# Cross attention with its scores and its weighing as three products of rounded and rest parts

## What was changed

Queries, keys, values and turned probabilities of cross attention are kept as rounded part and rest. ScalarE copies each new query tile to `xq_hi` and VectorE subtracts to `xq_lo`; the tile itself is now staged in one of two buffers (`stage`). Keys and values are split once per layer, in four pieces of 128x1024 each (`memory_halves`). ScalarE's copy of a turned tile writes `pxT_hi`, and VectorE, as the first thing of the following step, writes `pxT_lo` (L1595 of the changed kernel). The scores are three products for each of two feature tiles. The weighing is done for two steps at a time, 256 columns wide, three products for each of two key blocks and two feature tiles, after the odd step, and waits for `pxT_lo` of both.

The core of the diff (declarations of semaphores left out):

```diff
             ex_sb = sb("ex_sb", [P, 4, MEM], scope=scope)
-            pxT_sb = sb("pxT_sb", [P, 2, MEM], scope=scope)
+            pxT_hi = sb("pxT_hi", [P, 2, MEM // P, 2 * P], f32r, scope=scope)
+            pxT_lo = sb("pxT_lo", [P, 2, MEM // P, 2 * P], f32r, scope=scope)
...
-            xq = sb("xq", [P, KT, S], scope=scope)
+            xq_hi = sb("xq_hi", [P, KT, S], f32r, scope=scope)
...
+        with ExitStack() as scope:
+            below = sb("below", [P, KT, S], f32r, scope=scope)
+            xk_lo = sb("xk_lo", [P, KT, MEM], f32r, scope=scope)
+            xv_lo = sb("xv_lo", [P, MEM // P, D], f32r, scope=scope)
+            xk_hi = sb("xk_hi", [P, KT, MEM], f32r, scope=scope)
+            xv_hi = sb("xv_hi", [P, MEM // P, D], f32r, scope=scope)
+            xq_lo = sb("xq_lo", [P, KT, S], f32r, scope=scope)
...
+        def pair_place(p, n):
+
+            return p[:, n // 2 % 2, :, (n % 2) * P:(n % 2 + 1) * P]
+
+        def memory_halves(n):
+
+            if n < 2:
+                return [keys[:, n * HALF:(n + 1) * HALF, :] for keys in (xk, xk_hi, xk_lo)]
+            return [values[:, n - 2, :] for values in (xv, xv_hi, xv_lo)]
...
                         n = t - a.lag
                         act.wait_ge(a.turned, n + 1)
-                        if n >= 2:
+                        if a.narrow and n >= 4:
+                            act.wait_ge(a.weighed, 2 * (n // 2) - 2)
+                        elif n >= 2 and not a.narrow:
                             act.wait_ge(a.weighed, n - 1)
                         if a.dilated:
                             turned_dilated(a, n)
+                        elif a.narrow:
+                            nc.scalar.activation(pair_place(pxT_hi, n), a.turned_all(n).rearrange("p (b c) -> p b c", b=a.blocks),
+                                                 ACT.Copy).then_inc(a.pT, 1)
                         else:
...
+                        for n in range(4):
+                            v = UNITS[f"kv{layer}"] + n
+                            act.wait_ge(bank_out[v % 2], banks_out(v, 3))
+                        act.wait_ge(bank_done, 4 * u)
+                        for n in range(4):
+                            source, to, _ = memory_halves(n)
+                            nc.scalar.activation(to, source, ACT.Copy).then_inc(memory_hi, 1)
+
+                def query_head(k):
+                    act.wait_ge(bank_out[(u + k // 4) % 2], banks_out(u + k // 4, k % 4))
+                    nc.scalar.activation(xq_hi[:, k, :], stage[:, k % 2, :], ACT.Copy).then_inc(query_hi, 1)
+
+                def first_queries(m):
+                    if m == 0:
+                        root(f"xpre{layer}")
+                    query_head(m)
+
+                unit(u, first_queries, between=last_planned)
+                unit(u + 1, lambda m: query_head(4 + m), first_steps=(att_x[layer], exp_cross, 2), second=4)
                 attention(att_x[layer], exp_cross, 2, (3, head_split))
...
                 for t in steps:
+                    if a.narrow and 0 <= t - a.lag - 1 < a.n:
+                        n = t - a.lag - 1
+                        dve.wait_ge(a.pT, n + 1)
+                        if n >= 4:
+                            dve.wait_ge(a.weighed, 2 * (n // 2) - 2)
+                        nc.vector.tensor_tensor(pair_place(pxT_lo, n), a.turned_all(n).rearrange("p (b c) -> p b c", b=a.blocks),
+                                                pair_place(pxT_hi, n).bitcast(f32), ALU.subtract).then_inc(a.pT_lo, 1)
                     if t < a.n:
                         dve.wait_ge(a.scores, t + 1)
                         take(a, t, mid)
...
+                        for n in range(4):
+                            source, hi, lo = memory_halves(n)
+                            dve.wait_ge(memory_hi, 4 * layer + n + 1)
+                            nc.vector.tensor_tensor(lo, source, hi.bitcast(f32),
+                                                    ALU.subtract).then_inc(memory_lo, 1)
+
+                def query_rest(k):
+                    dve.wait_ge(query_hi, KT * layer + k + 1)
+                    nc.vector.tensor_tensor(xq_lo[:, k, :], stage[:, k % 2, :], xq_hi[:, k, :].bitcast(f32),
+                                            ALU.subtract).then_inc(query_lo, 1)
 
                 u = UNITS[f"xq{layer}"]
                 a = att_x[layer]
@@ -1737,10 +1798,17 @@
 
                         if n == 0 and m == 0:
                             dve.wait_ge(rstd_ready, STATS[f"xpre{layer}"] + 1)
+                        k = 4 * n + m
                         dve.wait_ge(bank_done, 4 * (u + n) + m + 1)
-                        nc.vector.scalar_tensor_tensor(xq[:, 4 * n + m, :], ps[:, 4 * ((u + n) % 2) + m, :],
+                        if k >= 2:
+                            dve.wait_ge(query_lo, KT * layer + k - 1)
+                        nc.vector.scalar_tensor_tensor(stage[:, k % 2, :], ps[:, 4 * ((u + n) % 2) + m, :],
                                                        XA_DH ** -0.5, rstd[:, :], ALU.mult, ALU.mult
                                                        ).then_inc(bank_out[(u + n) % 2], 1)
+                        if m >= 1:
+                            query_rest(k - 1)
+                        if m == 3:
+                            query_rest(k)
...
                         pe.wait_ge(a.probs, n + 1)
                         if n > 1:
-                            pe.wait_ge(a.pT, a.copies * (n - 1))
+                            pe.wait_ge(a.pT_lo if a.narrow else a.pT, a.copies * (n - 1))
                         for b in range(a.blocks):
                             last = nc.tensor.transpose(a.turn_banks(n, b),
                                                        a.e[:, n % (a.lag + 1), b * P:(b + 1) * P], ident[:, :])
                         last.then_inc(a.turned, 1)
                     if a.lag < t <= a.n + a.lag:
                         n = t - a.lag - 1
-                        pe.wait_ge(a.pT, a.copies * (n + 1))
-                        if n % a.steps == 0:
+                        if a.narrow and n % 2 == 0:
+                            continue
+                        pe.wait_ge(a.pT_lo if a.narrow else a.pT, a.copies * (n + 1))
+                        if n % a.steps < 1 + a.narrow:
                             o_free(n // a.steps)
-                        weigh(n // a.steps, n % a.steps, n).then_inc(a.weighed, 1)
+                        weigh(n // a.steps, n % a.steps, n).then_inc(a.weighed, 1 + a.narrow)
...
                 def scores_cross(h, s, t):
-                    v, m = divmod(XB * h + XB - 1, 4)
-                    pe.wait_ge(bank_out[(u + v) % 2], banks_out(u + v, m))
+                    pe.wait_ge(query_lo, KT * layer + XB * (h + 1))
                     for b in range(XB):
-                        last = nc.tensor.matmul(a.narrow_scores(t), xq[:, XB * h + b, s * P:(s + 1) * P],
-                                                xk[:, XB * h + b, :], start=(b == 0), stop=(b == XB - 1))
+                        k, c = XB * h + b, slice(s * P, (s + 1) * P)
+                        for p, (left, right) in enumerate(((xq_lo[:, k, c], xk_hi[:, k, :]), (xq_hi[:, k, c], xk_lo[:, k, :]),
+                                                           (xq_hi[:, k, c], xk_hi[:, k, :]))):
+                            last = nc.tensor.matmul(a.narrow_scores(t), left, right, start=(b == 0 and p == 0),
+                                                    stop=(b == XB - 1 and p == 2))
                     return last
 
                 def weigh_cross(h, s, n):
                     for d in range(XB):
+                        c = slice((XB * h + d) * P, (XB * h + d + 1) * P)
                         for b in range(MEM // P):
-                            c = (XB * h + d) * P
-                            last = nc.tensor.matmul(ps[:, a.cross_bank(XB * h + d), s * P:(s + 1) * P], xv[:, b, c:c + P], p_of(a, n, b),
-                                                    start=(b == 0), stop=(b == MEM // P - 1))
+                            hi, lo = [p[:, n // 2 % 2, b, :] for p in (pxT_hi, pxT_lo)]
+                            for p, (left, right) in enumerate(((xv_lo[:, b, c], hi), (xv_hi[:, b, c], lo), (xv_hi[:, b, c], hi))):
+                                last = nc.tensor.matmul(ps[:, a.cross_bank(XB * h + d), (s - 1) * P:(s + 1) * P], left, right,
+                                                        start=(b == 0 and p == 0), stop=(b == MEM // P - 1 and p == 2))
                     return last
 
                 def split_read(h):
@@ -2287,9 +2361,7 @@
                 cross = (a, scores_cross, a.exps, 1, weigh_cross, split_read, queries_out)
 
                 def cross_starts():
-                    for n in range(4):
-                        v = UNITS[f"kv{layer}"] + n
-                        pe.wait_ge(bank_out[v % 2], banks_out(v, 3))
+                    pe.wait_ge(memory_lo, 4 * (layer + 1))
```

(11 more changed lines are left out.)

## What the kernel has to compute

```
def memory_cross_attention(h, mem, mem_g, wq, wkv, wo):
    mn = rms_norm(mem, mem_g)
    q = (h @ wq).reshape(B, S, H, Dh)
    kv = (mn @ wkv).reshape(B, M, 2, H, Dh)
    s = jnp.einsum('bqhd,bkhd->bhqk', q, kv[:, :, 0]).astype(jnp.float32) * (Dh ** -0.5)
    p = jax.nn.softmax(s, axis=-1).astype(h.dtype)
    o = jnp.einsum('bhqk,bkhd->bqhd', p, kv[:, :, 1])
    return o.reshape(B, S, H * Dh) @ wo
```

## Baseline

| | us |
|---|---|
| median of three runs | 1905.82 |
| the profiled execution | 1902.94 |
| its span, first to last instruction | 1901.1 |
| TensorE busy | 1854.4 (98%) |
| VectorE busy | 1160.8 (61%) |
| ScalarE busy | 816.3 (43%) |
| GpSimd busy | 382.8 (20%) |

### One profiled run, no edit

The page is one execution under the profiler, slowest core; times in us unless marked ns, Lnnn a source line. Parts: engine busy times, 40 slices in busy tenths (PEclk is TensorE's granted clock), DMA queues, the critical chain, the costliest instruction groups (busy, mean ns, idle before and its releaser), DMA issues. The chain is left out here.

```text
span 1901.1 us, 28143 instructions
## 1 busy us (share of the span) xinstructions
PE 1854.4 (98%) x10762; PEld 1585.8 (83%) x10762; DVE 1160.8 (61%) x1647; ACT 816.3 (43%) x1433; POOL 382.8 (20%) x303
## 2 busy tenths in 40 slices
PE   9999999999999999999999999999999999999997
PEld 7785578889889888897889788897888898989897
DVE  6957956643787556766652356625474368847474
ACT  5216855434546253542123521225553355535362
POOL 0330006500022314103320033300200000522221
PEclk9999999999999999999999999999999999999999
DMA  4330014402233232322332022320351223232231
GB/s 166 121 100 23 1 49 146 150 12 89 79 93 108 89 110 81 119 74 83 98 105 75 31 92 89 99 68 34 134 177 56 67 68 111 78 111 93 95 109 48
DMA packets 99059, 167.73 MB, mean 88 GB/s; under 512 B 5632, under 2 KB 32384, under 8 KB 98688
## 3 DMA queue, kind: packets, MB, share of 16 engines
q1 hardware_dynamic: 98944, 166.15, 27.1%
HBM read 164.03 MB, written 2.10 MB: 87 GB/s over the span
## 5 line engine op out<-in xcount | busy, mean ns | idle before, releaser
L1245 DVE TENSOR_TENSOR w_lo<-raw,w_hi 128x1024 fp32r<-128x1024 f32 x256 | 332.6, 1322 | 255.9 <-ACT w_hi L738 254.4
L738 ACT ACTIVATE w_hi<-raw 128x1024 fp32r<-128x1024 f32 x256 | 264.6, 1057 | 355.4 <-PE ps L1919 344.1
L1919 PE MATMUL ps<-act_hi,w_lo 128*128 128x512 f32 x860 | 340.8, 396 | 6.9 <-DVE w_lo L1245 4.3
L1919 PE MATMUL ps<-act_lo,w_hi 128*128 128x512 f32 x864 | 336.4, 390 | 0.0
L1919 PE MATMUL ps<-act_hi,w_hi 128*128 128x512 f32 x860 | 335.6, 390 | 0.0
L1919 PEld LDWEIGHTS ps<-act_hi,w_lo 128*128 128x128 f32 x860 | 161.9, 188 | 45.2 <-DVE w_lo L1245 6.4
L1919 PEld LDWEIGHTS ps<-act_lo,w_hi 128*128 128x128 f32 x864 | 162.7, 188 | 35.0 <-issue 1.9
L1919 PEld LDWEIGHTS ps<-act_hi,w_hi 128*128 128x128 f32 x860 | 161.7, 188 | 34.1
L1919 PE MATMUL ps<-ff_lo,w_hi 128*128 128x512 f32 x448 | 177.0, 395 | 0.0
L1919 PE MATMUL ps<-ff_hi,w_hi 128*128 128x512 f32 x448 | 177.0, 395 | 0.0
L1919 PE MATMUL ps<-ff_hi,w_lo 128*128 128x512 f32 x448 | 177.0, 395 | 0.0
(11 more groups left out here) (252 smaller groups left out, 4030.2 us busy)
## 6 DMA issues: line engine op xcount, KB each, us to landing
raw<-in_db_w_qkv SPq DMA_DIRECT2D x72, 512.0 KB, 3.8
raw<-in_w_up SPq DMA_DIRECT2D x64, 512.0 KB, 3.7
raw<-in_w_down SPq DMA_DIRECT2D x64, 512.0 KB, 3.6
raw<-in_xa_wkv SPq DMA_DIRECT2D x32, 512.0 KB, 3.7
raw<-in_da_w_qkv SPq DMA_DIRECT2D x24, 512.0 KB, 3.9
raw<-in_xa_wq SPq DMA_DIRECT2D x16, 512.0 KB, 3.7
raw<-in_xa_wo SPq DMA_DIRECT2D x16, 512.0 KB, 3.7
raw<-in_da_w_o SPq DMA_DIRECT2D x8, 512.0 KB, 3.8
```

The source lines that it names most:

```text
L738: nc.scalar.activation(w_hi[:, g % 4], raw[:, g % 4], ACT.Copy).then_inc(w_hi_ready, 1)
L1245: nc.vector.tensor_tensor(w_lo[:, g % 4], raw[:, g % 4], w_hi[:, g % 4].bitcast(f32), ALU.subtract).then_inc(w_lo_ready, 1)
L1919: last = nc.tensor.matmul(ps[:, s + m, 0:width], left, right, start=(k == 0 and n == 0 and not early), stop=(k == KT - 1 and n == 2))
```

## A guess before measuring

TensorE was taken to bound the kernel, busy for nearly all of the span. Terms summed to 8.3 us a layer, 16.6 in both, giving 1919.5 on the profiled execution or 1922.4 on the median; forecast 1921.0, range 1909 to 1932.

## On the chip

The kernel now needs 0.98% more time.

The change makes the kernel slower: 1925.01 us median (1922.78 to 1925.13) against 1906.36 us, ratio 1.0098 with a 95% interval of 1.0083 to 1.0113; 1921.0 was forecast, in a range of 1909 to 1932. The profiled execution took 1922.78 us, 19.84 more than that of before.

The account below looks back on a forecast made before the run.

Parts of the forecast that it names:

- First query unit: Splitting memory and first queries ahead of the loop: hidden in idle time of ScalarE and VectorE, 0 us a layer.
- Start: Start of cross attention's loop: query tiles and rests through two staging buffers make step 6 late by 3.8 us a layer.
- Five pairs: Steps 6 to 15 of the loop: each pair 0.34 us longer, 1.7 us a layer.
- finished heads: Steps 8 and 12: VectorE's two subtractions delay the turned tile's rest and the weighing by 0.65 us each, 1.3 us a layer.
- Tail: Last weighings within the output projection: 4.68 us against 3.04, first projection product 0.1 us sooner, +1.5 us a layer.
- a rival at 12 us: TensorE's clock falls at the start of the loop, making three pairs per layer slower: 12 us more, 1933 us; 13%.
- The first half of that rival: Ahead of the loop TensorE idles 3.6 us from the first transposes to scores 4, and its clock falls.
- The second half: At the 1.2 GHz level three pairs in each layer take 2.0 us more each, 12 us in all.
- The rival of all the matmul time landing: TensorE stays the bound because the turned tile's rest is always ready for the weighing: 1895 us; 7%.
- the 10.9: Matmul time saved on TensorE over 32 steps at 0.34 us each, if all of it landed: 10.9 us.
- The estimate by the four passes for true fp32: Scores and weighing: three passes for four would save a quarter of 1.76 us a step, 14.1 us over 32 steps.
- 2.73 us against 1.86: In each pair, scores to weighing through VectorE and ScalarE takes 2.73 us; TensorE has 1.86 us of work, waiting 0.87.

Follow-up runs that it names:

- e3: Changed kernel plus 26 unread products on TensorE in the idle gap at the loop's start: 1923.84 us, 1.0098 of the kernel before.
- e6: Changed kernel with e1, e2 and e5, late query rests over four steps, projection's first weight pair bank by bank: 1896.75 us, 0.9954 of the kernel before.
- e8: Changed kernel with only the scores as three products, weighing one step at a time on unsplit tiles: 1911.7 us, 1.0035 of the kernel before.
- e1: Changed kernel with each pair's weighing and the split of a finished head one step later: 1912.17 us, 1.0046 of the kernel before.
- e5: Changed kernel with ScalarE's copy of the turned tile ahead of the exponential: 1920.24 us, 1.0083 of the kernel before.
- e2: Changed kernel with four staging places, query rests moved into steps 5 and 9, weights' copy earlier: 1915.81 us, 1.0061 of the kernel before.
- e4: Changed kernel with the edits of e1 and e2 together: 1907.68 us, 1.0008 of the kernel before.
- e7: e6 without the bank by bank order of the projection's first pair of weights: 1901.53 us, 0.9982 of the kernel before.

## Afterwards

### Why the prediction was right

By its steps, per layer:

1. *First query unit, 0.* TensorE has no new wait there.
2. *Start, +3.8.* Scores 0 to scores 6: 14.26 us before, 18.74 and 19.39 now, +4.5 and +5.1. Without the fall of the clock (e3) it is 403.48 - 385.56 = 17.92, +3.7. The serial part was sized well: 7.05 us to the maximum of step 2 against 7.15.
3. *Five pairs, +1.7, and 4. finished heads, +1.3.* From scores 6 at 401.96 to the transposes behind the last pair at 424.59: 22.63 us against 19.78, +2.85 for 3.0. Plain pairs 4.26 and 4.27 (forecast 4.30), with a head 4.92 and 4.91.
5. *Tail, +1.5.* 436.86 - 424.59 = 12.27 against 430.11 - 419.22 = 10.89, +1.4. The last weighing waited 0.93 us.

Sum 8.7 and 9.4 us for a forecast of 8.3: 18.1 against 16.6. Of the 4.0 us between the forecast of 1921.0 and the median, 1.5 are these; 1.8 lie outside cross attention and have no cause shown.

The size that was off is the clock's, which the sum left at nothing and a rival at 12 us. The first half of that rival came true: 3.36 us of idle time behind two transposes, and the granted clock fell, in mid-kernel. The Trainium skill, "TensorE: Matmul & The Clock Gate", section "Why this matters for your kernels", warned of it, and e3 agrees with it: with products in the gap the clock stayed at 1.00. Where the clock fell behind 1.84 to 2.06 us, the gaps were shorter than those that this section warns of, and the traces decide. The second half did not come true: the lower level lasted for 4.6 and 6.1 us of work, not three pairs, and cost 0.8 and 1.5 us.

The rival of all the matmul time landing failed for the reason given, the order of the chain. e6 shows that the orders and the two staging buffers stood in its way: with them changed 9.4 us are won, some 8 of them beside the projection's wait, for the 10.9. The rate was chosen by the rows, a fifth of the fp32 products' time. e8 bears it out: a step is 1.978 - 1.83 = 0.15 us shorter, as the earlier trace rows have it (0.86 - 0.71). The estimate by the four passes for true fp32 in the Trainium skill, "FP8 and Floating Point Precision", section "Matmul Precision", is a quarter, 0.215 us of 0.86; e8 measured 0.15.

### What to carry to other kernels

Where one engine is nearly always busy and the others are half idle, follow an added operation from its latest input to its first reader in issue order, and set its length against what the busy engine has to do meanwhile: 2.73 us against 1.86 decided the pairs here, not the 10.9 us of matmul time. A chain that is too long is mended by order: one step more of lag took 0.5%, placing work that isn't needed yet behind the first maxima 0.4%; by the traces both together took less than their sum, as VectorE and ScalarE came to be the limit. And look at each idle gap of TensorE for two prices, the gap and the clock behind it.

### What the runs showed of the hardware

- The clock fell behind or within 3.36 us of idle time in every run that had it (the changed kernel, e1, e5 and e8, both layers), and behind the 1.84 to 2.06 us ahead of the projection in some places only: not in the changed kernel nor in e5, in one layer of e1, e2 and e3, in both of e4 and e7. The length of the gap alone doesn't tell; what does stays open. It can also come late: ahead of scores 4 the clock fell 0.4 to 2.1 us before the work began again, at the projection in six of seven places 0.5 to 1.5 us after.
- Its return came 4.6 us after work began in one layer and 6.1 in the other, with the same instructions, and 2.9 to 6.2 us over e1, e5 and e8.
- Behind transposes the second rounded product starts 0.20 us after the first (402.83 to 403.03) instead of 0.12, behind a wait 0.22 (404.70 to 404.92): a change of type costs 0.1 us or less here, where 0.15 was taken. e1's whole pair, 3.29 us, is the 3.28 that the prediction has without any.
